# Eighteen small products of the matrix of ones behind the last sum of squares, at five borders

### What is the reference?

```python
def rms_norm(x, g):
    xf = x.astype(jnp.float32)
    y = xf * lax.rsqrt(jnp.mean(xf * xf, axis=-1, keepdims=True) + NORM_EPS)
    return (y * g.astype(jnp.float32)).astype(x.dtype)
...
    x = x + g_m * (merged @ w_out)
    h = rms_norm(x, norm_ffn_g) * (1 + sc_f) + sh_f
    gate, up = jnp.split(h @ ffn_w_gate_up, 2, axis=-1)
    x = x + g_f * ((jax.nn.silu(gate) * up) @ ffn_w_down)
```

### What was edited?

At the five borders TensorE issues, directly behind the last sum and ahead of the pair of products, 18 float32 products of the 128x128 matrix of ones with itself, 128 columns each. They write the first 128 columns of the PSUM bank that the pair's first product claims and overwrites; nothing reads them.

```diff
+BUSY = 18
...
+            def keep_busy(p):
+
+                bank = claim(Count(p))
+                for _ in range(BUSY):
+                    MM(ps[:, bank, 0:P], ones[:], ones[:], start=True, stop=True)
...
                     last_sums(Count(Q))
+                    keep_busy(PR)
...
                 last_sums(Count(Q + 16))
+                keep_busy(PR + P_GU)
                 pair_of_products((TI + G_GU, TI + G_GU + 1), PR + P_GU, H + KD)
...
+            keep_busy(P_B2)
             pair_of_products((G_B2, G_B2 + 1), P_B2, H0)
...
             last_sums(Count(Q1))
+            keep_busy(P_MLP)
```

### What did one profiled run look like?

How to read it: one execution, slowest core, us unless ns; L and a number is a source line. 1 busy time by engine, 2 the same in 40 slices (tenths; PEclk the granted TensorE clock), 3 DMA queues, 4 the chain that set the end, 5 groups by cost and what they waited for, 6 DMA issues and landing times.

```text
span 2977.8 us, 44528 instructions
## 1 busy us (share of the span) xinstructions
PE 2853.7 (96%) x18104; PEld 2235.4 (75%) x18104; DVE 1596.5 (54%) x2265; ACT 693.1 (23%) x1185; POOL 1665.8 (56%) x1334
## 2 busy tenths in 40 slices
PE   3999998999999999999999999999999999899998
PEld 2766777888877767778888777777777777688786
DVE  5678776555224674444332385676466547362342
ACT  2344211000013442111000124233323333210001
POOL 3534567778765234576677744344445434566663
PEclk7999999999999999999999999999999999999999
DMA  7523554343323111232223221121112212222221
GB/s 258 145 92 124 179 170 136 127 148 143 134 98 91 34 59 64 71 113 85 93 98 105 97 65 54 53 68 66 47 60 67 67 53 67 78 84 94 92 99 57
DMA packets 100034, 285.47 MB, mean 96 GB/s; under 512 B 25998, under 2 KB 33934, under 8 KB 99598
## 3 DMA queue, kind: packets, MB, share of 16 engines
q1 hardware_dynamic: 83232, 274.75, 27.4%
q10 hardware_dynamic: 16622, 8.21, 1.3%
HBM read 280.76 MB, written 6.06 MB: 96 GB/s over the span
## 4 chain that ended last, share of the span: by engine, by line
PE 85%; DVE 10%; issue 2%; ACT 1%; DMA 1%; DVEq 0%; POOL 0%; ACTq 0%; POOLq 0%
PE ps L325 24%; PE ps L327 23%; PE ps L326 23%; PE ps L1208 3%; PE ps L1037 3%; PE ps L1047 2%; PE ps L1057 2%; DVE dB L1932 1%; PE ps L1253 1%; DMA raw<-in_weights_dram 1%; DVE raw L1452 1%; PE ps L1350 1%; PE ps L1330 0%; DVE mg L1563 0%; PE ps L1258 0%
## 5 line engine op out<-in xcount | busy, mean ns | idle before, releaser
L529 POOL TENSOR_TENSOR wR<-raw,wR 128x512 fp32r<-128x512 f32 (+1 forms) x862 | 1191.3, 1401 | 37.5
L525 POOL CAST wR<-raw 128x1024 fp32r<-128x1024 f32 (+3 forms) x468 | 480.1, 1026 | 1241.5 <-PE ps L327 1153.4
L325 PE MATMUL ps<-hR,wR 128*128 128x512 f32 x2320 | 944.6, 407 | 57.2 <-DVE hR L1496 53.4
L326 PE MATMUL ps<-hR,wR 128*128 128x512 f32 x2320 | 910.6, 392 | 0.0
L327 PE MATMUL ps<-hR,wR 128*128 128x512 f32 x2320 | 910.2, 392 | 0.0
L325 PEld LDWEIGHTS ps<-hR,wR 128*128 128x128 f32 x2320 | 439.2, 189 | 174.3 <-issue 82.5
L327 PEld LDWEIGHTS ps<-hR,wR 128*128 128x128 f32 x2320 | 439.0, 189 | 94.8
L326 PEld LDWEIGHTS ps<-hR,wR 128*128 128x128 f32 x2320 | 439.9, 190 | 87.7 <-issue 4.8
L1452 DVE CUSTOM_DVE_ANT_0 raw<-raw,cs 128x1024 f32<-128x1024 f32 x96 | 144.3, 1519 | 18.8 <-DMA raw<-in_weights_dram 11.2
L1503 DVE SCALAR_TENSOR_TENSOR xT<-ps,lm,xT 128x512 f32<-128x512 f32 x32 | 24.0, 751 | 216.2 <-PE ps L327 216.1
L325 PE MATMUL ps<-act_f,wR 128*128 128x512 f32 x352 | 137.7, 391 | 0.0
(11 more groups left out here) (358 smaller groups left out, 4016.5 us busy)
## 6 DMA issues: line engine op xcount, KB each, us to landing
raw<-in_weights_dram SPq DMA_DIRECT2D x490, 512.0 KB, 3.3
raw<-in_weights_dram SPq DMA_DIRECT2D x50, 128.0 KB, 2.4
raw<-in_weights_dram SPq DMA_DIRECT2D x16, 256.0 KB, 2.9
bias_copies<-bias_rows ACTq DMA_DIRECT2D x2, 1905.0 KB, 10.0
bias<-bias_copies ACTq DMA_DIRECT2D x16, 224.0 KB, 8.9
xT<-in_x_dram SPq DMA_DIRECT2D x1, 2048.0 KB, 12.1
out_dram<-xT SPq DMA_DIRECT2D x4, 512.0 KB, 2.7
raw<-in_weights_dram SPq DMA_DIRECT2D x4, 192.0 KB, 2.9
```

Of the source, the lines that this page charges most:

```text
L325: mm(out, w_hi, r_hi, start=first, stop=False)
L326: mm(out, w_hi, r_lo, start=False, stop=False)
L525: nc.gpsimd.tensor_copy(wR[:, u, 0, 0:cols], raw[:, r % RING, 0:cols]).then_inc(hi_done, 1)
L529: ins = nc.gpsimd.tensor_tensor(wR[:, u, 1, part], raw[:, r % RING, part], wR[:, u, 0, part], ALU.subtract)
```

### How fast was the old version?

| what | value |
|---|---|
| median of 3 runs | 2980.66 us (2979.38 to 2981.62) |
| profiled execution | 2979.6 us, span 2977.8 us |
| TensorE busy | 2853.7 us, 96% |
| VectorE / ScalarE / GpSimd busy | 54% / 23% / 56% |
| mean granted clock | 0.985 |

### Faster or slower?

Change in run time: -0.27%.

| kernel | median (us) | runs | ratio to before, 95% interval |
|---|---|---|---|
| before | 2980.66 | 11 | |
| after | 2973.13 (2970.29 to 2975.78) | 11 | 0.9973 [0.9964, 0.9981] |

A forecast was written before the change was run, and what follows sets the result against it. The prediction took the norm on ScalarE and VectorE, not TensorE, to bound the kernel at the borders, with TensorE idle and its clock falling. 2980.7 - 12.2 = 2968.5, put at 2969.0 us; range 2964.5 to 2979.5 us.

The forecast's parts named there:

- The main cause, TensorE's clock: At the five borders TensorE's clock falls to half while it idles (5.24 us at one); keeping it up wins 12.2 us.
- the two pieces of idle time that are left: At each border, about 1.6 us ahead of the last sum and 1.6 us behind the added products; clock expected to stay up.
- the added products stay off the path: Behind the last sum, 18 products take about 3.8 us, ending near 512.8, before the first tile at 514.4; nothing is delayed.
- The prediction's rival: At each border the clock falls anyway, products take 7.6 us and delay the pair 2 us: 2991 us; chance of slower 0.07.
- a term of the sum: Clock loss at the five borders: 2.6 us at the first, about 2.8, 2.0, 3.0 and 1.8 at the others, 12.2 in all.
- what is won stays won: After the borders TensorE bounds nearly all that follows (96% busy), so the whole 12.2 us reaches the kernel's time.

### Why was the prediction right, and where its sum was too large?

The forecast was 2969.0 us, within 2964.5 to 2979.5, for a gain of 12.2 us from TensorE's clock; measured were 2973.13 us and a gain of 7.5.

**The main cause, TensorE's clock, was right.** Before, TensorE waited 5.2 to 5.8 us at each border while ScalarE took the root and VectorE made the first normalized tile. The granted clock fell from 2.4 to 1.2 GHz, and 9 to 14 of the next pair's 48 products ran at 0.43 us instead of 0.23. With 18 small products in the wait the granted clock was 1.00 through the whole border, and the five pairs together took 7.4 us less from first to last start (13.28 to 11.50 us at the first); the median went from 2980.66 to 2973.13 us, 7.5 us. With 4 products instead of 18 the clock fell again, the pairs took 12.35 to 13.59 us, and the time was that of the kernel before (ratio 0.9999 [0.9989, 1.0008]). With 9 products the clock stayed at one border of the trace and fell at four; the pair took 11.48 us where it stayed and 12.20 to 13.34 us where it fell, and the ratio was 0.9986 [0.9976, 0.9995]. So it is the clock, and neither the presence of the products nor a quicker start of the pair. That the two pieces of idle time that are left would not let the clock fall was an expectation for which the prediction had no row; in the trace they were 1.44 to 1.56 us ahead of the sum and 1.19 to 1.77 us behind the products, and it held at all five borders.

The Trainium skill's page "TensorE: Matmul & The Clock Gate", section "Part 1: The HAM clock gate (the "warmup" mystery)", says that "the default state is throttled, and activity releases the throttle". By that rule work without a use keeps the clock, and the traces agree: 0.64 and then 0.50 without the products, 1.00 with them. From start to start of products of 512 columns the same section has 426.7 ns at half clock, with which the 0.43 us here agrees. At full clock it has 215.7 ns; these products with their weight loads stand 227 ns apart, and the measurement decides.

**That the added products stay off the path was right.** The prediction had them end before the first normalized tile. They were put at 3.8 us and took 4.18 us, with 1.22 us left before the first tile. The price of the opposite was measured: with 36 products they took 8.20 us, the pair began 2.55 us late at the first border, and the time was that of the kernel before (ratio 1.0003 [0.9993, 1.0013]) although the clock stayed at full level at every border. The prediction's rival was that the clock falls in spite of the 18 products, which then run at half rate and hold each pair back by 2 us. The delay of a late pair is borne out in size, but the rival itself happened at no border in the trace.

**The step that failed is a term of the sum: 12.2 us for the five borders, where the traces give 7.4.** The prediction let the pair at full clock end 1.37 us, the time of six products, behind VectorE's eighth tile. Measured, it is 2.25 us at the first border: the eighth tile is ready at 522.45 + 1.42 = 523.87 us, and the last product starts at 525.89 and gives way 0.23 us later. VectorE spends two operations of 0.75 us per tile, but for the eighth there is no further tile to scale, so tiles seven and eight come only 0.67 us apart. TensorE starts the seventh's six products at 523.26 and has twelve in a row from there, 2.9 us. The row that told this stood in the trace before, as one record of two VectorE operations in 1.41 us; it was read for its end only. In the kernel before it cost nothing, since TensorE was far behind. This is 0.9 us at each border, 4.4 us of the 4.8 missing. Of the rest 0.35 us stands at the start of the second block, where VectorE waits 0.51 us instead of 0.16 us ahead of its last two tiles; the prediction had carried the first border's pace over to it. With 36 products, where the tiles lay ready, the pair took 10.77 us rather than 11.50, so in the kernel after it is VectorE's pace that holds the pair and not the clock.

**That what is won stays won was right for the median, not for each run.** The prediction held it because TensorE is busy 96% of the span. The five pairs took 7.4 us less in the traces, and the medians differ by 7.5 us, but the two traces differ by only 5.6 us in span. In that of the kernel after the clock fell once more in the attention of layer 2, for 3.4 us, which cost 1.6 us, and at the wait of 4.35 us in the second block it stayed down for 10.24 us against 3.41 before, which cost 1.85 us; a fall of 3.41 us later on, which only the trace of before has, gave 1.6 us back. So the near equality of 7.4 and 7.5 is in part luck. The 11 runs of the kernel after lie between 2970.29 and 2975.78 us, and their times follow their mean granted clock: 0.993 in the fastest, 0.992 in five from 2972.07 to 2973.13 us, 0.991 in five from 2974.01 to 2975.78 us. That falls like these make the difference is likely but not shown, as only one run has a trace. With the long wait filled as well, the clock was full from 62.7 us to 2960.5 us, and five runs had a median of 2970.39 us, ratio 0.9964 [0.9950, 0.9978]; the interval overlaps that of the change alone, 0.9973 [0.9964, 0.9981], so this last step is seen in the trace (3.2 us at that wait) and not shown by the times.

### What carries over to other kernels?

Where TensorE waits some microseconds for a chain of other engines, look at the granted clock behind the wait, not only at the wait: products without a use, on operands and a bank that are free, can be worth more than they cost, if they end before the awaited data comes. Size them by the wait that the timeline shows: here, with 5.4 us from the end of the sum to the first tile, 4 did nothing, 9 gave half, 18 gave 7.5 us, and 36 gave it all back. And work out what the stretch would take at full clock from every engine that feeds it, down to the spacing of the last tiles: the faster TensorE only brought VectorE's pace to light.

### What was not expected of the hardware?

- The clock fell where TensorE had no idle time at all in the records. In the trace of the kernel after it was busy for all of 966.00 to 979.80 us, and the clock was 0.50 from 979.80 on. The last it did before were 16 records of a 64-column weight, 16 of products with one column and the first of a product of 512. The kernel before ran the same instructions at full clock, as did the kernels with 4, 9 and 36 products and the one with the long wait filled.
- At two borders of one run, the same idle time ahead of the same routine can keep the clock or lose it: with nine products 3.23 us of idle time left it at 1.00 and 3.20 us at 0.86 over the pair.
- At the wait of 4.35 us in the second block the clock stayed low although TensorE was at work again: its records fill 5.94 of the last 6.8 us of the fall.

```profile
1737.60:1744.40 6.80, 5.94 (x16) 3.60 (x15) 4.76 (x10) 4.20 (x6) 1.57 (x2) 0.50 0.23 78
```
